# Expert chunks of a mixture-of-experts trunk, run expert by expert or pair by pair

## What was changed

Two experts' tokens are gathered at once: `put_in` and the gathered tokens are 256 columns wide, the first 128 for a pair's even expert and the rest for the odd one, so that there are four gathers of 32 matmuls in place of eight, each matmul with 256 columns in place of 128. The units of a pair are loaded in the order of one run of 14 chunks: the first gate and up units of the second expert are used ahead of the first expert's last down units. Between the two experts, the first one's output is put back between the two gate units of the second expert's second chunk, and the sums in banks 2 and 3 are opened again after VectorE has added it. To make room, `silu` writes straight to `ex_act`, the turned hidden values take the place of the norm weights, and the final norm weights are loaded after the experts into the place of the gathered tokens. In the diff, removed lines that stand in the listing above are mostly left out.

```diff
--- before.py
+++ after.py
...
         assert at[0] <= nc.sbuf_usable_end, at[0]
         at[0] = region
-        ex_hi = place("ex_hi", [P, KT, P], F32R)
-        ex_lo = place("ex_lo", [P, KT, P], F32R)
-        ex_act = place("ex_act", [P, 512], F32)
-        ex_sil = place("ex_sil", [P, 512], F32)
+        final_w = nc.alloc_sbuf_tensor_at("final_w", [P, D], F32, offset=region)
+        ex_hi = place("ex_hi", [P, KT, 2 * P], F32R)
+        ex_lo = place("ex_lo", [P, KT, 2 * P], F32R)
+        assert at[0] <= after_xT, at[0]
+        at[0] = norm_w_at
         exT_hi = place("exT_hi", [P, 4, P], F32R)
         exT_lo = place("exT_lo", [P, 4, P], F32R)
...
         ey_lo = place("ey_lo", [P, D], F32R)
         assert at[0] <= cst_at, at[0]
         at[0] = cst_at + CONST_AT["cos"][0] * 4
-        put_in = place("put_in", [P, 2, P], F32R)
+        put_in = place("put_in", [P, 2, 2 * P], F32R)
...
+                def gate_up(n, e, col, r):
+                    for w in (gate, up):
+                        for h in range(2):
+                            load(n, wide_unit(w, e * D + h * 512, col), r)
+                            n += 1
...
+                    r, e, turn_over = pair * FCH, pair * 2, base + 4 + (FCH - 1) * RAW
+                    gate_up(base, e, 0, r)
+                    rest_of(base + 4, e, r)
+                    gate_up(turn_over, e + 1, 0, r)
+                    for h in range(2):
+                        load(turn_over + 4 + h, deep_unit(down, e * FF + ((FCH - 1) * 512 + h * 2 * P)), r)
+                    rest_of(turn_over + RAW, e + 1, r)
+                    for h in range(2):
+                        load(base + PAIR_UNITS - 2 + h,
+                             deep_unit(down, (e + 1) * FF + ((FCH - 1) * 512 + h * 2 * P)), r)
...
+                for k in range(4):
+                    o = ps[:, (6, 4)[half] + k // 2, (k % 2) * SEQ:(k % 2) * SEQ + SEQ]
+                    d = slice((4 * half + k) * P, (4 * half + k + 1) * P)
                     for t in range(2):
-                        mm(o, tok_hi[:, t, k * P:k * P + P], put_in[:, t, :], start=(t == 0), stop=False)
-                        last = mm(o, tok_lo[:, t, k * P:k * P + P], put_in[:, t, :], start=False, stop=(t == 1))
-                    if k % 4 == 3:
-                        last.then_inc(gathered_ps, 1)
+                        mm(o, tok_hi[:, t, d], put_in[:, t, :], start=(t == 0), stop=False)
+                        last = mm(o, tok_lo[:, t, d], put_in[:, t, :], start=False, stop=(t == 1))
+                last.then_inc(gathered_ps, 1)
             def experts(base, done):
-                gather(done + 1)
+                def ex_unit(j, odd, kt0, bank, r=0):
+                    wait_split(pe, j, r)
+                    s, slots = j % SPLIT, slice(odd * P, odd * P + P)
+                    for k in range(4):
+                        cols = slice(k * 512, k * 512 + 512)
+                        last = three(ps[:, bank, :], ex_hi[:, kt0 + k, slots], ex_lo[:, kt0 + k, slots],
+                                     w_hi[:, s, cols], w_lo[:, s, cols],
...
+                pe.wait_ge(put_in_ready, done // 2 + 1)
+                for half in range(2):
+                    gather(half)
...
+                    ex_unit(base + h, 0, 4 * h, 0)
+                def pair_of(p, last_one):
+                    r = p * (2 * FCH)
                     f = r + done * FCH
...
+                    e = p * 2 + done
                     def turn(n):
                         pe.wait_ge(hidden_ready, n + FCH)
...
+                        slots = slice(odd * P, odd * P + P)
...
+                                      share[:, t, bass.ds(p * 2 + odd, 1)], start=(t == 0), stop=(t == 1))
+                        last.then_inc(put_back_ps, 1)
+                    def back_of(odd):
+                        pe.wait_ge(ey_lo_ready, e + odd + 1)
+                        pe.wait_ge(put_back_ready, e + odd + 1)
+                        for t in range(2):
+                            for half in range(2):
+                                o, cols = ps[:, 4 + 2 * t + half, :], slice(half * 512, half * 512 + 512)
+                                mm(o, put_back[:, t * P:t * P + P], ey_hi[:, cols], start=True, stop=False)
+                                last = mm(o, put_back[:, t * P:t * P + P], ey_lo[:, cols], start=False, stop=True)
+                            last.then_inc(back_ps, 1)
+                    def step(j, odd, n, v):
+                        pe.wait_ge(ex_silu, n)
                         for h in range(2):
...
+                            ex_unit(j + h, odd, 4 * h, 0, v)
+                        turn(n)
                         for h in range(2):
...
+                            ex_unit(j + 2 + h, odd, 4 * h, 1, v)
+                        pe.wait_ge(exT_lo_ready, n)
+                        down(j + 4, v, False)
+                    for h in range(2):
+                        ex_unit(base + 2 + h, 0, 4 * h, 1, r)
+                    pe.wait_ge(res_added, e * 2 + 6)
+                    put_back_of(0)
+                    pe.wait_ge(routed, 1)
+                    open_sums([2, 3])
+                    with pe.Fori(0, FCH - 1) as i:
+                        step(base + 4, 0, f + i + 1, r + i)
+                    j = base + 4 + (FCH - 1) * RAW
+                    pe.wait_ge(ex_silu, f + FCH)
+                    for h in range(2):
+                        ex_unit(j + h, 1, 4 * h, 0, r)
+                    turn(f + FCH)
+                    for h in range(2):
+                        ex_unit(j + 2 + h, 1, 4 * h, 1, r)
+                    pe.wait_ge(exT_lo_ready, f + FCH)
+                    down(j + 4, r, True)
+                    j += RAW
+                    pe.wait_ge(ex_silu, f + (FCH + 1))
+                    ex_unit(j, 1, 0, 0, r)
+                    back_of(0)
+                    ex_unit(j + 1, 1, 4, 0, r)
+                    pe.wait_ge(res_added, e * 2 + 8)
+                    turn(f + (FCH + 1))
+                    put_back_of(1)
+                    open_sums([2, 3])
+                    for h in range(2):
+                        ex_unit(j + 2 + h, 1, 4 * h, 1, r)
+                    pe.wait_ge(exT_lo_ready, f + (FCH + 1))
+                    down(j + 4, r, False)
+                    with pe.Fori(0, FCH - 2) as i:
+                        step(j + RAW, 1, f + i + (FCH + 2), r + i)
+                    turn(f + 2 * FCH)
+                    if not last_one:
+                        pe.wait_ge(put_in_ready, p + (done // 2 + 2))
+                        gather(0)
+                    pe.wait_ge(exT_lo_ready, f + 2 * FCH)
+                    if not last_one:
+                        pe.wait_ge(put_back_ready, e + 2)
+                        pe.wait_ge(slot_w_ready, e + 2)
+                        gather(1)
+                    down(base + PAIR_UNITS - 2, r, True)
+                    if not last_one:
                         for h in range(2):
...
+                            pe.wait_ge(ex_lo_ready, p * 2 + (done + 3 + h))
+                            ex_unit(base + PAIR_UNITS + h, 0, 4 * h, 0, r)
+                    back_of(1)
+                with pe.Fori(0, NEXP // 2 - 1) as p:
...
                 if q:
                     act.wait_ge(normed, 2 * q)
-                act.dma_start(norm_w[:], weights[q].partition_broadcast(P)).then_inc(norm_w_in, 16)
+                act.dma_start(norm_w[:] if q < 4 else final_w[:], weights[q].partition_broadcast(P))\
...
-                    for half in range(2):
+                    for half, banks in enumerate((ps[:, 6:8, :], ps[:, 4:6, :])):
                         act.wait_ge(gathered_ps, n + half)
-                        run(ex_hi[:, 4 * half:4 * half + 4, :],
-                            ps[:, 5 + half, :].rearrange("p (k t) -> p k t", k=4), ACT.Copy).then_inc(ex_hi_ready, 1)
-                def expert(pair, odd, last_one=False):
-                    e, r, n = pair * 2 + odd, pair * FCH, base + odd * FFN_UNITS
...
+                    def round_out(odd, unit):
+                        act.wait_ge(unit_used, unit)
+                        act.wait_ge(slot_w_ready, e + odd + 1)
+                        run(ey_hi[:], ps[:, 2:4, :].rearrange("p b n -> p (b n)"), ACT.Copy, scale=slot_w[:, 0:1])\
+                            .then_inc(ey_hi_ready, 1)
+                    def step(m, c, w, splits=(8, 9, 10, 11), between=None):
                         split_hi(act, m + 6, w)
                         split_hi(act, m + 7, w)
                         turn(c + 1)
+                        if between:
+                            between()
                         silu(c + 1, w * DEEP + (m + 6))
                         for j in splits:
                             split_hi(act, m + j, w)
...
+                            step(base + RAW * s, f + i * 2 + s, r + i)
+                    step(base + RAW * (FCH - 1), f + (FCH - 1), r)
```

(196 more changed lines are left out.)

103 lines of the change are left out of this document (22 added, 81 removed).

## The program it belongs to

```python
def swiglu(h, w_gate, w_up, w_down):
    return (jax.nn.silu(h @ w_gate) * (h @ w_up)) @ w_down

def moe_swiglu(h, w_router, w_gate, w_up, w_down):     # h: 256 x 1024
    top_v, top_i = lax.top_k(h @ w_router, 2)
    top_p = jax.nn.softmax(top_v, axis=-1)
    combine = jnp.sum(jax.nn.one_hot(top_i, 8) * top_p[..., None], axis=-2)
    out = jnp.zeros_like(h)
    for e in range(8):                                   # w_gate[e], w_up[e]: 1024 x 3584, w_down[e]: 3584 x 1024
        out = out + combine[..., e:e + 1] * swiglu(h, w_gate[e], w_up[e], w_down[e])
    return out
...
return rmsnorm(x, final_norm_w)
```

## Where the time went without the edit

| | |
|---|---|
| time, median of 3 runs | 1828.59 us (1828.51 to 1829.33) |
| span of the profiled execution | 1827.1 us |
| TensorE (PE) busy | 1787.5 us, 98% |
| TensorE weight loads (PEld) busy | 1469.8 us, 80% |
| VectorE (DVE) busy | 1319.3 us, 72% |
| ScalarE (ACT) busy | 1060.4 us, 58% |
| HBM traffic over the span | 485 MB read, 266 GB/s |
| mean granted TensorE clock | 0.984 of full speed |

### One profiled run, no edit

The page is one execution under the profiler, slowest core; times in us unless marked ns, Lnnn a source line. Parts: engine busy times, 40 slices in busy tenths (PEclk is TensorE's granted clock), DMA queues, the critical chain, the costliest instruction groups (busy, mean ns, idle before and its releaser), DMA issues.

```text
span 1827.1 us, 22923 instructions
## 1 busy us (share of the span) xinstructions
PE 1787.5 (98%) x8459; PEld 1469.8 (80%) x8459; DVE 1319.3 (72%) x940; ACT 1060.4 (58%) x810; POOL 0.8 (0%) x7
## 2 busy tenths in 40 slices
PE   7999999999989999999999999999999999999996
PEld 5887887888867988878888888888888888888885
DVE  6554555444465545658888888888888888888886
ACT  4444444334343444447767777677777677677774
POOL 0000000000000000000000000000000000000000
PEclk9999999999999899989999999999999999999999
DMA  9444554555534445649999999989899999899990
GB/s 336 147 139 140 183 200 165 199 184 184 190 132 151 139 140 205 248 179 347 367 341 356 367 330 366 365 326 379 334 344 364 339 364 368 322 365 358 325 341 25
DMA packets 207190, 486.68 MB, mean 266 GB/s; under 512 B 8572, under 2 KB 8740, under 8 KB 207140
## 3 DMA queue, kind: packets, MB, share of 16 engines
q1 hardware_dynamic: 206420, 483.41, 73.5%
q10 hardware_dynamic: 720, 2.62, 0.4%
HBM read 484.96 MB, written 1.05 MB: 266 GB/s over the span
## 4 chain that ended last, share of the span: by engine, by line
PE 97%; DVE 1%; ACT 1%; issue 0%; DMA 0%; DVEq 0%; ACTq 0%
PE ps L502 30%; PE ps L503 29%; PE ps L504 29%; PE ps L550 3%; PE ps L851 1%; PE ps L850 1%; PE ps L627 1%; PE ps L630 0%; PE ps L912 0%; PE ps L913 0%; DVE w_lo L380 0%; DVE wide L1251 0%; PE ps L555 0%; DMA res<-in_x_dram 0%; PE ps L714 0%
## 5 line engine op out<-in xcount | busy, mean ns | idle before, releaser
L380 DVE TENSOR_TENSOR w_lo<-raw,w_hi 128x2048 fp32r<-128x2048 f32 x290 | 661.4, 2290 | 268.5 <-ACT w_hi L374 265.8
L374 ACT ACTIVATE w_hi<-raw 128x2048 fp32r<-128x2048 f32 x290 | 552.6, 1917 | 296.0 <-PE ps L504 294.4
L380 DVE TENSOR_TENSOR w_lo<-deep,w_hi 128x2048 fp32r<-128x2048 f32 x168 | 382.4, 2290 | 72.0 <-ACT w_hi L374 70.0
L374 ACT ACTIVATE w_hi<-deep 128x2048 fp32r<-128x2048 f32 x168 | 319.2, 1919 | 96.4 <-PE ps L504 96.2
L502 PE MATMUL ps<-w_hi,ex_hi 128*128 128x512 f32 x896 | 355.9, 397 | 0.0
L504 PE MATMUL ps<-w_hi,ex_lo 128*128 128x512 f32 x896 | 350.2, 391 | 0.0
L503 PE MATMUL ps<-w_lo,ex_hi 128*128 128x512 f32 x896 | 349.8, 390 | 0.0
L502 PE MATMUL ps<-w_hi,xT_hi 128*128 128x512 f32 x672 | 267.2, 398 | 7.4 <-DVE xT_lo L1258 4.2
L503 PE MATMUL ps<-w_lo,xT_hi 128*128 128x512 f32 x672 | 264.0, 393 | 0.0
L504 PE MATMUL ps<-w_hi,xT_lo 128*128 128x512 f32 x672 | 263.6, 392 | 0.0
L504 PEld LDWEIGHTS ps<-w_hi,ex_lo 128*128 128x128 f32 x896 | 168.6, 188 | 36.1
(11 more groups left out here) (211 smaller groups left out, 1592.3 us busy)
## 6 DMA issues: line engine op xcount, KB each, us to landing
raw<-in_w_in_dram SPq DMA_DIRECT2D x60, 1024.0 KB, 5.1
deep<-in_moe_w_gate_dram SPq DMA_DIRECT2D x56, 1024.0 KB, 6.4
deep<-in_moe_w_up_dram SPq DMA_DIRECT2D x56, 1024.0 KB, 6.7
raw<-in_moe_w_up_dram SPq DMA_DIRECT2D x56, 1024.0 KB, 6.7
raw<-in_moe_w_down_dram SPq DMA_DIRECT2D x56, 1024.0 KB, 5.5
raw<-in_moe_w_gate_dram SPq DMA_DIRECT2D x56, 1024.0 KB, 6.9
deep<-in_moe_w_down_dram SPq DMA_DIRECT2D x56, 1024.0 KB, 6.0
raw<-in_dense_w_gate_dram SPq DMA_DIRECT2D x14, 1024.0 KB, 5.0
```

The source lines that it names most:

```text
L374: nc.scalar.activation(w_hi[:, j % SPLIT, :], unit, ACT.Copy).then_inc(hi_ready, 1)
L380: nc.vector.tensor_tensor(w_lo[:, j % SPLIT, :], source(j)[0], w_hi[:, j % SPLIT, :].bitcast(F32), ALU.subtract).then_inc(lo_ready, 1)
```

## Forecast, written ahead of the run

The prediction took TensorE to set the end among the experts. Gathers save 13.7 us, less 1.5 us at the start and 3 us at hand-overs: 9.2 us, so 1819.4 us, range 1812.5 to 1826.

## Timing with the edit

| | before | after |
|---|---|---|
| time, median of 19 runs each | 1829.06 us (1827.32 to 1831.46) | 1825.12 us (1821.67 to 1827.05) |
| span of the profiled execution | 1827.1 us | 1823.3 us |
| TensorE busy | 1787.5 us | 1782.3 us |
| VectorE busy | 1319.3 us | 1318.5 us |

A forecast was written before the change was run, and what follows sets the result against it.

The forecast's parts named there:

- TensorE paces the experts, and a removed gather comes off: Among the experts: TensorE sets the end, so what it no longer issues comes off, unless another engine's work is exposed.
- A pair's gather at 3.8 us, 13.7 us saved: Inside the stream: seven gathers (25.2 us) become three of 32 x 0.12 = 3.8 us (11.5 us), 13.7 us less.
- The pace of 0.12 us: In a pair's gather: matmuls with 256 columns start 0.12 us apart, against 0.11 us each with 128 columns.
- The matmuls of gate, up, down and put-back stay the same in number: Among the experts: these matmuls keep their number, and the new order of chunks by itself removes nothing.
- The dearer start, 1.5 us more: First gather, before the stream: wider matmuls and wider copies on ScalarE and VectorE lie in the open, about 1.5 us more.
- The hand-over within a pair, 0.7 us each: Between a pair's experts: TensorE waits for VectorE's residual additions with one unit as cover, 0.7 us for four pairs, 3 us.
- The tail, taken as unchanged: End of the kernel: the tail and the later load of the norm weights were taken to cost nothing more.
- The strongest way to a slower kernel: Both hand-overs of a pair: VectorE a split (2.3 us) behind, eight times, 18.4 us, giving 1834.8 us; slower had chance 0.10.

## Looking back

### Why the prediction came out right in direction and too large in size

**The main cause.** The change takes 12.9 us of gathers off TensorE, and 7.4 us, more than half of that, were given back because it also moved exT_hi and exT_lo, the turned hidden values. These two are the stationary tiles of the down matmuls: TensorE loads them, and w_hi and w_lo stream past. The change moved their start from 128 bytes over a multiple of 512 to 416 bytes over one, which is 160 over a multiple of 256. There each of the 1344 down matmuls starts 0.2332 us after the last one in place of 0.2285 us. With the changed kernel's two tiles 224 bytes further on, 128 over a multiple of 512 again (the tiles put right, in what follows; 480 bytes of small tiles were moved out of the way for it), the distance was 0.2278 us and the time 1817.56 us, ratio 0.9945 (0.9931 to 0.9958), against 0.9979 (0.9972 to 0.9985) as the change was made. With the same small tiles moved and the two tiles on a multiple of 512 it was slow: 0.2329 us and 1824.93 us, ratio 0.9982 (0.997 to 0.9993). The kernel before with only these two tiles 32 bytes further on (and one tile moved aside) slowed to 1836.4 us, ratio 1.0047 (1.0033 to 1.006).

**Where the time went, in the profiled executions.** Gathers inside the stream: seven of 3.6 us before, three of 4.11 us after, 12.9 us less. A pair of experts took 250.30 us before, 249.56 us after and 247.72 us with the tiles put right. The 1.84 us between the last two is the placement; four pairs make it 7.4 us. What the new hand-over within a pair costs is what is left of a pair: 249.56 - 250.30 + 3.10 - 1.84 = 0.52 us, or 2.1 us for four pairs. From the matmuls of the routing to the end of the first up units 2.0 us less; the tail from the last put-back on 1.2 us more (14.1 against 12.9 us); ahead of the experts 0.4 us more. Together -12.9 + 7.4 + 2.1 - 2.0 + 1.2 + 0.4 = -3.8 us, as the spans say (1827.1 and 1823.3 us). The split between placement and hand-over depends on what one compares with. Against the kernel before, a pair's down matmuls hold TensorE for 79.50 us in place of 78.15 us, 5.4 us over four pairs; with the tiles put right they hold it for 77.74 us, less than before the change, and why less no run shows.

**TensorE paces the experts, and a removed gather comes off: right.** With each gather multiplied twice the kernel took 1840.41 us, 15.3 us more than the changed kernel; 3 x 3.65 us in the stream and about 3.3 us at the start are 14.2 us of it, and the first gather began 1.0 us later. With the two tiles put right, 2.58 of the 3.0 us of gathers that the change removes from a pair came off it.

**A pair's gather at 3.8 us, 13.7 us saved: nearly right.** It measured 4.11 us, and 12.9 us were saved. The pace of 0.12 us held: with each gather multiplied twice, 64 matmuls took 7.77 us. The other 0.3 us are two late starts. After the turns the gather's second matmul starts 0.20 us behind the first. And at its middle the new order has TensorE wait for exT_lo before the second half, here 0.2 us. In the timelines of TensorE and VectorE:

```profile
1051.83 0.28 PE L863 MATMUL ps<-put_in,tok_lo 128*128 128x256 f32 x1
1052.07 0.36 PE L862 MATMUL ps<-put_in,tok_hi 128*128 128x256 f32 x1
1052.27 0.28 PE L863 MATMUL ps<-put_in,tok_lo 128*128 128x256 f32 x1
...
1051.14 0.68 DVE L1636 TENSOR_TENSOR exT_lo<-ps,exT_hi 128x512 fp32r<-128x512 f32 x1
```

With the tiles put right the pause is 0.1 us longer, and the second half again starts 0.25 us behind the end of exT_lo; with the doubled gather there is no pause.

**"The matmuls of gate, up, down and put-back stay the same in number", so nothing was charged for them: this step failed.** The number stayed, the cost of each down matmul did not. With 7.4 us for it, the forecast's 9.2 us would have been 1.8 us; the measured 3.9 us come from the start and the other terms below. The diff has the lines that move exT_hi and exT_lo to the norm weights' place, and the forecast had no term for them. The Trainium skill, in "SBUF — State Buffer", section "Operand start alignment", asks only that an operand start at a multiple of its element size, and says that this is about legality, not speed. The runs agree: all the starts tried are legal for 4-byte elements, and yet they differ in time, in one and the same layout by 5.8 us (1824.93 us on a multiple of 512, 1819.18 us 384 bytes over one). In "TensorE: Matmul & The Clock Gate", section "Step-by-step: what each phase is for", it says that loading the next tile's weights does not steal SBUF read bandwidth from the running matmul. Here the weight loads lie under the matmuls, and yet the pace follows the address of the tile that they load, by 2%: in this stream such a load is not free of effect on the pace, whatever the reason. The loads themselves are recorded with 188 ns at either start, and what makes the difference no run here shows.

**The dearer start, 1.5 us more: wrong in sign.** The first gather began 0.8 us later, half of it because the routing was 0.4 us later and half because put_in for two experts takes longer, but the first up units ended 1.7 us earlier. The forecast took the wider matmuls to be dearer in this slow first gather. At the low clock they were not: a gather's matmuls started 0.21 us apart with 128 columns, before,

```profile
806.91 0.41 PE L850 MATMUL ps<-put_in,tok_hi 128*128 128x128 f32 x1
807.13 0.41 PE L851 MATMUL ps<-put_in,tok_lo 128*128 128x128 f32 x1
```

and with 256 columns, after:

```profile
806.99 0.41 PE L862 MATMUL ps<-put_in,tok_hi 128*128 128x256 f32 x1
807.21 0.41 PE L863 MATMUL ps<-put_in,tok_lo 128*128 128x256 f32 x1
```

The whole first gather took 6.2 us before and 5.9 us after. The larger part is the clock behind it: the first 48 gate and up matmuls took 13.25 us before and 11.06 us after. In stretches of the timeline (us, busy time of each engine, granted clock, DMA share, GB/s), after:

```profile
805.00:812.00 7.00, 5.84 (x33) 5.67 (x34) 4.29 (x8) 1.67 (x2) 0.00 (x0) 0.76 0.38 125
812.00:817.00 5.00, 5.00 (x23) 4.07 (x22) 3.62 (x3) 2.50 (x3) 0.00 (x0) 1.00 0.09 35
```

and before:

```profile
805.00:812.00 7.00, 7.00 (x34) 6.90 (x35) 3.03 (x3) 1.18 (x2) 0.00 (x0) 0.55 0.46 150
812.00:817.00 5.00, 5.00 (x15) 3.85 (x15) 2.89 (x2) 0.53 (x2) 0.00 (x0) 0.60 0.06 20
```

In both the clock fell from its level of 2.4 GHz to that of 1.2 GHz just after the first gather began, behind a short idle; it was back near 809.4 us after and near 816 us before. Why the low clock ended sooner was not tried.

**The hand-over within a pair, 0.7 us each: right in kind, 0.52 us by the sum above.** In the timeline of the changed kernel two steps are long there, which were not before: the gate matmul ahead of the put-back holds TensorE for 0.38 us and the one ahead of the next turn for 0.50 us, in place of 0.23 us each, 0.42 us together.

**The tail, taken as unchanged: 1.2 us off.** In the changed kernel the last put-back matmuls ran with a granted clock of 0.57, behind an idle of 2.5 us on VectorE's ey_lo; before, behind an idle of the same length, with 1.00. With the turned tiles put right the last put-back ran with 1.00 too, and the tail took 12.8 us. So it is not the tail's own work that grew; what decides the clock there was not tried.

**The strongest way to a slower kernel**, VectorE a whole unit of w_lo behind at every hand-over, did not come about: in the changed kernel TensorE waits 0.3 us in all for w_lo among the experts.

### What to carry to other kernels

When a change moves a tile, look up its new start address and compare it with those of the tiles read beside it, before counting its matmuls as unchanged: here 1344 matmuls whose stationary tile starts 32 bytes beyond a fast start (416 bytes over a multiple of 512, where 384 is fast) cost 7.4 us, more than half of the 12.9 us of gathers that the change removed. A difference of 5 ns in the mean duration of one unchanged group is the sign, and it is easily read in the groups of the two profiles. Price a removed or widened operation by the distance between starts, and add the late starts where it begins and where the new order makes it wait; and leave the clock at a start or an end out of a sum of a few microseconds, or give it its own range.

### What the runs showed of the hardware that was not expected

TensorE's pace in a stream of float32r matmuls (128x128 stationary, 512 columns moving, full clock), by the start of the stationary tiles exT_hi and exT_lo, the moving tiles being 128 bytes over a multiple of 512:

| start over a multiple of 512 | the same over a multiple of 256 | kernel | pace, us |
|---|---|---|---|
| 128 | 128 | before | 0.2285 |
| 128 | 128 | changed, tiles 224 on | 0.2278 |
| 384 | 128 | changed, tiles 480 on | 0.2281 |
| 0 | 0 | changed, tiles 96 on | 0.2329 |
| 0 | 0 | changed, tiles 96 on, ring of transfers moved by 512 | 0.2327 |
| 416 | 160 | changed | 0.2332 |
| 160 | 160 | before, tiles 32 on, with and without that move of the ring | 0.2332 |
| 448 | 192 | changed, tiles 32 on, ring moved by 512 | 0.2332 |

Of the six starts the two that are 128 over a multiple of 256 are fast, the four others slow. In the changed kernel nearly every step is longer, and not a few: of the down matmuls' steps up to 0.26 us, 838 of 1230 took 227 ns or less before the change and 9 of 1237 after it. Open is whether a start of 128 over a multiple of 256 is fast by itself, or because w_hi and w_lo, which stream past, start so too: the moving tiles were not moved.
